# Token-wise norm factors spread by TensorE, and attention-out as three rounded products, in a two-block transformer layer pair

### What is the reference?

```python
def rms_norm(x, g):
    xf = x.astype(jnp.float32)
    y = xf * lax.rsqrt(jnp.mean(xf * xf, axis=-1, keepdims=True) + EPS)
    return (y * g.astype(jnp.float32)).astype(x.dtype)
...
h = rms_norm(x, attn_norm_g[l])
proj = jnp.matmul(h, w_in[l])          # conv, q, k, v, gates
conv_out = conformer_conv(u_conv, ...) # depthwise conv, layer_norm, silu
q = rms_norm(q, q_norm_g[l])
k = rms_norm(k, k_norm_g[l])
attn_out = diff_attention(q, k, v, lam, subln_g[l], lam_init)  # ends in rms_norm(o, subln_g) * (1 - lam_init)
merged = (gates[:, :, 0] * jnp.matmul(conv_out, w_conv_out[l])
          + gates[:, :, 1] * jnp.matmul(attn_out, w_attn_out[l]))
x = x + jnp.matmul(merged, w_out[l])
h2 = rms_norm(x, ffn_norm_g[l])
x = x + hierarchical_moe(h2, ...)      # 32 experts
# second block follows
```

### What was edited?

Three norms (key, convolution variance, attention result) sum their squares with the token on the partition: the squares are the stationary operand and a column or two of ones moves past, so the root and the reciprocal act on a few columns (32 for queries and keys together, 2, and 8). A function `spread` brings the factors back along the row: one TensorE product for each column of factors, with that column broadcast as the stationary operand and the identity moving. VectorE then multiplies by the factors out of PSUM. Queries and keys share one root and one reciprocal (`inverse_roots`), which moves ahead of the rest of gate unit 1; the key factors are spread after gate unit 0. Attention-out becomes three rounded products: ScalarE rounds `w_attn_out` in three pieces (into `hT`, where the normed rows lay, and into the two halves of `sq`, where the squares lay) and the attention result into the place of the values; VectorE writes the rests. The product is ordered in two groups of four output chunks, in each all of hi·hi, then lo·hi, then hi·lo.

```diff
@@ -126,7 +126,10 @@
         turn[b] += 1
         place[u] = (b, turn[b])
 
+    sums = {("on", 0): ("osum", 0), ("var", 0): ("vsum", 0)}
     for i, u in enumerate(uses):
+        if u in sums:
+            put(sums[u], i % 8)
         if u is not None:
             put(u, i % 8)
     last = [(len(uses) + i) % 8 for i in range(8)]
...
-        OUT_READY = [{a: len(OUT_HI[0]) * u + i + 1 for i, (a, _, _) in enumerate(OUT_HI[u])} for u in range(2)]
+        AO_HI = [(0, 2, parts["hT"]), (2, 3, parts["sq"][:, 1024:2048]), (3, 4, parts["sq"][:, 0:1024])]
+        AO_READY = {0: 1, 2: 2, 3: 3}
+        ao_hi = [part[:, 1024 * (kk - a):1024 * (kk - a) + 1024] for a, b, part in AO_HI for kk in range(a, b)]
+        attn_hi, attn_lo = parts["vtok"], parts["qko"][:, 8 * T:12 * T]
+        OUT_READY = [{a: len(AO_HI) + len(OUT_HI[0]) * u + i + 1 for i, (a, _, _) in enumerate(OUT_HI[u])} for u in range(2)]
...
@@ -804,19 +814,34 @@
                     linear(("gt", m), w, m % 4, hT)
 
             b = begin(pe, ("qn", 0))
-            pe.wait_ge(S["squares"], SQUARES["qn"] + 2)
-            for t in range(TT):
-                for h in range(4):
-                    mm = pe.matmul(b[:, 8 * t + 2 * h:8 * t + 2 * h + 2], sq[:, T * h + P * t:][:, 0:P], C("halves"),
-                                   start=True, stop=True)
+            for i, name in enumerate(("qn", "kn")):
+                pe.wait_ge(S["squares"], SQUARES[name] + 2)
+                for t in range(TT):
+                    for h in range(4):
+                        at = 16 * i + 8 * t + 2 * h
+                        mm = pe.matmul(b[:, at:at + 2], sq[:, 1024 * i + T * h + P * t:][:, 0:P], C("halves"),
+                                       start=True, stop=True)
             filled(mm, ("qn", 0))
-            for i in range(2):
-                b = begin(pe, ("kn", i))
-                pe.wait_ge(S["squares"], SQUARES["kn"] + i + 1)
-                filled(pe.matmul(b[:, :], C("blk64"), sq[:, 1024 + 512 * i:][:, 0:512], start=True, stop=True), ("kn", i))
+
+            def spread(use, factors):
+
+                b = begin(pe, use)
+                for at, r in factors:
+                    n = P // r.shape[1]
+                    for c in range(r.shape[1]):
+                        mm = pe.matmul(b[n * c:n * c + n, at:at + P], r[:, c:c + 1].broadcast_to([P, n]), ident,
+                                       start=True, stop=True)
+                filled(mm, use)
+
+            def key_factors():
+
+                pe.wait_ge(S["token_inv"], INVERSE["kn"])
+                for i in range(2):
+                    spread(("kn", i), [(T * h + P * t, k_root[:, 8 * t + 4 * i + 2 * h:][:, 0:2]) for h in range(2) for t in range(TT)])
 
             def block1_scores(h):
-                pe.wait_ge(S["qk_ready"], 2)
+                for i in range(2):
+                    copied(pe, ("kn", i))
                 for c in range(2):
                     scores(("s1", 2 * h + c),
                            [(a, b - a, qko[64 * c:64 * c + 64, h * T + t * P:h * T + t * P + P],
...
@@ -824,6 +849,7 @@
                             for t, (a, b) in enumerate(KEPT)])
 
             split_gates(0)
+            key_factors()
             split_gates(1)
             block1_scores(0)
             block1_scores(1)
...
@@ -837,8 +863,16 @@
                 mm = pe.matmul(b[:, 0:T], ones, big[:, (16 + c) * T:(17 + c) * T], start=(c == 0), stop=(c == 3))
             filled(mm, ("mu", 0))
             gates(13, 1)
-            norm_sum(("var", 0), sq[:, 1024:2048], 4)
-            gates(14, 2)
+            b = begin(pe, ("vsum", 0))
+            pe.wait_ge(S["squares"], SQUARES["var"] + 2)
+            for t in range(TT):
+                for c in range(4):
+                    mm = pe.matmul(b[:, t:t + 1], sq[:, 1024 + c * T + P * t:][:, 0:P], ones[:, 0:1], start=(c == 0), stop=(c == 3))
+            filled(mm, ("vsum", 0))
+            gates(14, 1)
+            pe.wait_ge(S["token_inv"], INVERSE["var"])
+            spread(("var", 0), [(P * t, var_r[:, t:t + 1]) for t in range(TT)])
+            gates(15, 1)
             freed.append(used[5])
             block1_scores(2)
             block1_scores(3)
...
@@ -864,11 +898,17 @@
                 scores(("o1", h), [(P * kt, T - P * kt, vtok[:, 512 * kt + P * h:][:, 0:P],
                                     sq[:, 512 * h + T * kt:][:, 0:T - P * kt], kt == 0, kt == 1) for kt in range(2)])
             linear(("co", 4), w_conv, 4, big[:, 16 * T:20 * T], 4)
+            b = begin(pe, ("osum", 0))
+            pe.wait_ge(S["squares"], SQUARES["on"] + 2)
+            for h in range(4):
+                for t in range(TT):
+                    mm = pe.matmul(b[:, 2 * h + t:2 * h + t + 1], sq[:, T * h + P * t:][:, 0:P], ones[:, 0:1], start=True, stop=True)
+            filled(mm, ("osum", 0))
+            linear(("co", 5), w_conv, 5, big[:, 16 * T:20 * T], 4)
+            pe.wait_ge(S["token_inv"], INVERSE["on"])
             for i in range(2):
-                b = begin(pe, ("on", i))
-                pe.wait_ge(S["squares"], SQUARES["on"] + i + 1)
-                filled(pe.matmul(b[:, :], ones, sq[:, 512 * i:512 * i + 512], start=True, stop=True), ("on", i))
-            for m in range(5, 8):
+                spread(("on", i), [(T * h + P * t, on_r[:, 4 * i + 2 * h + t:][:, 0:1]) for h in range(2) for t in range(TT)])
+            for m in range(6, 8):
                 linear(("co", m), w_conv, m, big[:, 16 * T:20 * T], 4)
             pe.wait_ge(S["mem_root"], 6)
             for i in range(4):
...
@@ -890,18 +930,24 @@
                 if k == 7:
                     filled(mm, ("kx", m))
 
-            w = u1024(pre_unit(pe, 1))
-            for half in range(2):
-                pe.wait_ge(S["attn_out"], half + 1)
-                for m in range(4):
-                    b = begin(pe, ("ao", m)) if half == 0 else bank[PLACE[("ao", m)][0]]
-                    for kk in (2 * half, 2 * half + 1):
-                        mm = pe.matmul(b[:, 0:T], w[:, kk, P * m:P * m + P], qko[:, (8 + kk) * T:(9 + kk) * T],
-                                       start=(kk == 0), stop=(kk == 3))
-                    if half:
-                        filled(mm, ("ao", m))
-            for m in range(4, 8):
-                linear(("ao", m), w, m, qko[:, 8 * T:12 * T], 4)
+            w_lo = u1024(ring_r[1])
+            for ms in (range(4), range(4, 8)):
+                for which, x in enumerate((attn_hi, attn_hi, attn_lo)):
+                    for kk in range(4):
+                        if ms[0] == 0:
+                            if which < 2 and kk in AO_READY:
+                                pe.wait_ge(S[("out_hi", "out_lo")[which]], AO_READY[kk])
+                            if which == 0 and kk % 2 == 0:
+                                pe.wait_ge(S["mrg_hi"], kk // 2 + 1)
+                            if which == 2 and kk % 2 == 0:
+                                pe.wait_ge(S["mrg_lo"], kk // 2 + 1)
+                        for m in ms:
+                            b = begin(pe, ("ao", m)) if (which, kk) == (0, 0) else bank[PLACE[("ao", m)][0]]
+                            w = w_lo[:, kk] if which == 1 else ao_hi[kk]
+                            mm = pe.matmul(b[:, 0:T], w[:, P * m:P * m + P], x[:, kk * T:kk * T + T],
+                                           start=(which == 0 and kk == 0), stop=(which == 2 and kk == 3))
+                            if (which, kk) == (2, 3):
+                                filled(mm, ("ao", m))
             freed += [used[1], used[QVP]]
             filled(pe.matmul(begin(pe, ("rb", 0))[:, 0:36], ones, W("b_r"), start=True, stop=True), ("rb", 0))
             wr = W("w_r").rearrange("p (k n) -> p k n", k=DC)
...
@@ -1522,9 +1567,7 @@
             for t in range(TT):
                 move(("v", t), vtok[:, 512 * t:512 * t + 512], 512)
             b = arrive(act, ("qn", 0))
-            emptied(act.activation(q_root, b[:, 0:16], ACT.Sqrt, bias=EPS, scale=1.0 / 64), ("qn", 0))
-            for i in range(2):
-                root(("kn", i))
+            emptied(act.activation(qk_root, b[:, 0:32], ACT.Sqrt, bias=EPS, scale=1.0 / 64), ("qn", 0))
             round_gates(2)
             gates(0, 4)
             gates(4, 4)
...
@@ -1535,11 +1578,20 @@
             square(big[:, 16 * T:20 * T], sq[:, 1024:2048], 1024)
             gates(13, 1)
             load_sqrt()
-            root(("var", 0))
+            b = arrive(act, ("vsum", 0))
+            emptied(act.activation(var_r, b[:, 0:2], ACT.Sqrt, bias=EPS, scale=1.0 / 512), ("vsum", 0))
             gates(14, 1)
             act.wait_ge(S["conv_z"], 4)
             signal(act.activation(sq[:, 1024:2048], big[:, 16 * T:20 * T], ACT.Sigmoid), "conv_sig")
             gates(15, 1)
+
+            def round_attn_out(i):
+
+                a, b, part = AO_HI[i]
+                signal(act.activation(part, ring[1][:, 1024 * a:1024 * b], ACT.Copy), "out_hi")
+
```

(80 more changed lines are left out.)

### What did one profiled run look like?

How to read it: one execution, slowest core, us unless ns; L and a number is a source line. 1 busy time by engine, 2 the same in 40 slices (tenths; PEclk the granted TensorE clock), 3 DMA queues, 4 the chain that set the end, 5 groups by cost and what they waited for, 6 DMA issues and landing times.

```text
span 1039.6 us, 14331 instructions
## 1 busy us (share of the span) xinstructions
PE 905.5 (87%) x6040; PEld 659.7 (63%) x6040; DVE 459.2 (44%) x806; ACT 352.4 (34%) x560; POOL 6.1 (1%) x13
## 2 busy tenths in 40 slices
PE   6999999999888957858676766999999989999997
PEld 6969978955246411413222231488999989999886
DVE  6799858511010010100101010198666676888852
ACT  5453474311010000100000010349565645656542
POOL 0000000000000000000000000000100000000000
PEclk9999999999899987978888896999999999999999
DMA  9775533989999999999999999972524245664551
GB/s 323 260 267 190 215 122 131 413 335 416 420 409 427 407 431 421 425 427 426 428 419 430 423 429 424 402 283 82 180 91 157 94 149 163 195 207 167 167 197 41
DMA packets 78333, 301.27 MB, mean 290 GB/s; under 512 B 4035, under 2 KB 30788, under 8 KB 62658
## 3 DMA queue, kind: packets, MB, share of 16 engines
q1 hardware_dynamic: 76624, 298.83, 73.1%
q10 hardware_dynamic: 1314, 1.07, 0.4%
q0 software_dynamic: 336, 0.53, 0.3%
HBM read 298.84 MB, written 1.05 MB: 288 GB/s over the span
## 4 chain that ended last, share of the span: by engine, by line
PE 57%; DMA 28%; DVE 8%; ACT 3%; SPq 1%; issue 1%; DVEq 0%; PEldq 0%; ACTq 0%
PE bank L1404 11%; DMA ring<-in_w_gate_e_dram 9%; DMA ring<-in_w_down_e_dram 8%; DMA ring<-in_w_up_e_dram 8%; PE bank L1071 7%; PE bank L1422 6%; PE bank L1295 3%; PE bank L1310 3%; PE bank L774 3%; PE bank L1129 3%; PE bank L683 2%; PE bank L710 2%; DVE big L1961 2%; DMA qvpr<-in_w_down_e_dram 2%; PE bank L1101 2%; PE bank L947 2%
## 5 line engine op out<-in xcount | busy, mean ns | idle before, releaser
L1071 PE MATMUL bank<-ring,big 128*32 128x512 f32 x768 | 163.9, 717 | 77.8 <-DMA ring<-in_w_up_e_dram 40.3
L1071 PEld LDWEIGHTS bank<-ring,big 128*32 128x32 f32 x768 | 38.9, 128 | 195.0 <-issue 91.1
L352 DVE TENSOR_TENSOR ring_parts<-ring,ring_parts 128x2048 fp32r<-128x2048 f32 (+1 forms) x54 | 118.8, 2248 | 37.1 <-ACT ring_parts L344 36.9
L344 ACT ACTIVATE ring_parts<-ring 128x2048 fp32r<-128x2048 f32 (+1 forms) x54 | 98.5, 1874 | 53.3 <-DMA ring<-in_w_up_dram 26.7
L1404 PE MATMUL bank<-mrg_parts,ring_parts 128*128 128x256 f32 x640 | 82.3, 281 | 0.0
L2248 DVE TENSOR_TENSOR xT<-bank,xT 128x512 f32<-128x512 f32 x32 | 22.1, 692 | 134.5 <-PE bank L1115 134.5
L1404 PEld LDWEIGHTS bank<-mrg_parts,ring_parts 128*128 128x128 f32 x640 | 78.5, 189 | 0.0
L2205 DVE TENSOR_TENSOR big<-big,const 128x128 f32<-128x128 f32 x14 | 3.5, 289 | 153.7 <-PE bank L1058 153.7
L1071 PE MATMUL bank<-hs,big 128*32 128x512 f32 x128 | 67.9, 683 | 0.0
L1101 PE MATMUL bank<-ring,big 128*32 128x512 f32 x336 | 46.0, 676 | 17.6 <-DMA ring<-in_w_down_e_dram 14.8
L1071 PE MATMUL bank<-qvpr,big 128*32 128x512 f32 x112 | 60.8, 695 | 0.6 <-DMA qvpr<-in_w_gate_e_dram 0.6
(11 more groups left out here) (417 smaller groups left out, 1623.4 us busy)
## 6 DMA issues: line engine op xcount, KB each, us to landing
ring<-in_w_up_e_dram SPq DMA_DIRECT2D x24, 2048.0 KB, 28.8
ring<-in_w_gate_e_dram SPq DMA_DIRECT2D x24, 2048.0 KB, 22.0
ring<-in_w_down_e_dram SPq DMA_DIRECT2D x17, 2048.0 KB, 21.1
ring<-in_w_in_dram SPq DMA_DIRECT2D x12, 2048.0 KB, 14.2
ring<-in_w_up_dram SPq DMA_DIRECT2D x22, 1024.0 KB, 7.3
ring<-in_w_down_e_dram SPq DMA_DIRECT2D x12, 1024.0 KB, 20.1
ring<-in_w_down_dram SPq DMA_DIRECT2D x5, 2048.0 KB, 8.2
ring<-in_w_out_dram SPq DMA_DIRECT2D x4, 2048.0 KB, 9.5
```

Source lines behind the costliest of these rows:

```text
L344: signal(act.activation(pairs[stage][u % 3][0][:, part], raws[stage][u % 3][:, part], ACT.Copy), stage + "_hi")
L352: signal(eng.tensor_tensor(lo[:, part], raws[stage][u % 3][:, part], hi[:, part].bitcast(F32), ALU.subtract), name)
L1071: mm = pe.matmul(bank[part][CAP * j:CAP * j + CAP, :], xeT[:, c, CAP * j:CAP * j + CAP], w[j][c], start=(c == 0), stop=(c == DC - 1))
```

### How fast was the old version?

| what | value |
|---|---|
| time, median of 3 runs | 1042.3 us (1041.31 to 1043.13) |
| profiled execution, span | 1039.6 us, 14331 instructions |
| TensorE (PE) busy | 905.5 us (87%) |
| VectorE (DVE) busy | 459.2 us (44%) |
| ScalarE (ACT) busy | 352.4 us (34%) |
| PE, DVE, ACT busy between 60 and 80 us | 20.00, 19.13, 14.28 |
| the same between 80 and 100 us | 20.00, 19.86, 5.65 |
| the same between 100 and 120 us | 19.80, 18.72, 9.12 |
| the same between 140 and 160 us | 18.07, 11.96, 16.20 |
| the same between 160 and 180 us | 19.11, 18.42, 7.71 |
| weight DMA from 240 to 260 us | 431 GB/s, all DMA engines busy |
| chain that ended last | PE 57%, DMA 28%, DVE 8%, ACT 3% |
| wide reciprocals on DVE, 128x512 | 4 of 3349 ns |

### Did it help?

Change in run time: +0.82%.

| | before | after |
|---|---|---|
| time, median of 5 runs | 1043.13 us (1041.31 to 1043.9) | 1051.78 us (1047.72 to 1055.34) |
| profiled execution's own time, span | 1042.3, 1039.6 us | 1055.34, 1053.5 us |
| instructions | 14331 | 14566 |
| PE, DVE, ACT busy | 905.5, 459.2, 352.4 us | 915.3, 450.5, 354.7 us |

The change made the kernel slower: ratio 1.0082, 95% interval 1.0062 to 1.0102, which is 8.6 us (6.5 to 10.6). The profiled execution of after is the slowest of its five, so its span overstates the loss; its single steps are what counts here.

What follows compares the result with a forecast made beforehand. TensorE is almost always busy, but VectorE arrives level with it at the convolution's mean, whose delay reaches the end whole. 7.2 + 0.5 + 1.6 - 3.5 = +5.8 us, rounded up to 6, gives 1048.3 us, between 1043.0 and 1052.0.

Steps and rivals of the forecast that it cites:

- the mechanism: Key norm: VectorE multiplies by factors TensorE spreads only after the first gate unit, so the convolution's mean slips by 7.2 us.
- a price that was too high: Key norm's spreading on TensorE: 16 float32 products priced at 1.78/8 = 0.22 us each.
- the sums by token: Key norm on TensorE: 8 products take 1.68 us, so 16 end near 77.4.
- gate unit 0 at 88.9: TensorE after the sums: 96 rounded products at 11.10/93 = 0.12 us, ending at 88.9.
- spreading the key factors: TensorE after gate unit 0: 16 float32 products at 0.22 us, ending at 92.5.
- the rests of gate unit 2 start at 93.3 us: VectorE, after the last key multiplication, estimated at another 0.8 us: start at 93.3 instead of 86.11.
- the mean slips by 7.2 us: Convolution's mean, behind the late gate rests: slips by 7.2 us to 125.2.
- TensorE waits about 4 us: At the convolution's mean: TensorE, 3.3 us later by its own work, waits about 4 us.
- the later parts: After the mean: variance +0.5 us, attention norm +1.6 us, attention-out 15.0 to 11.5, -3.5 us.
- a delay at the mean should reach the end whole: From mean to expert stage: its weight stream starts as TensorE frees slots, so a delay should reach the end whole.
- The way in which it could have ended on the other side: VectorE finds slack for late key factors; TensorE's work +1.9 us, about 3 us of waits gone: 1041 us; faster 0.08.
- The forecast's sum of costs on the busiest engine alone: TensorE's work only, in the strongest other way: 3.3 + 0.5 + 1.6 - 3.5 = +1.9 us.

### Why was the prediction right?

The forecast was 1048.3 us (1043.0 to 1052.0), slower with chance 0.82. Measured were 1051.78 against 1043.13 us, ratio 1.0082 (1.0062 to 1.0102): the direction was right, the time lies inside the range near its upper end, and the mechanism was the one named. That the single steps came so near is in part luck: a price that was too high stood in for half of a cost that was missing.

The main cause: VectorE multiplies the keys by factors that TensorE spreads only after the first gate unit, and everything behind that multiplication in VectorE's instruction stream (the rests of gate unit 2, then the last two convolution chunks) waits with it. In the profile VectorE stands still for 9.4 us there, and the convolution's mean starts 8.7 us later, at 126.64 instead of 117.97 us. About 2.9 us of the 8.7 are a second cause, a lower TensorE clock in the row of narrow sums and behind it: with eight of the sixteen sums moved behind the first gate chunk the granted clock stayed at 1.00 there, and the mean still came 5.8 us late, at 123.79 us, by the round trip alone.

In times: with only VectorE's order changed (rests and the first taps ahead of the multiplication; the reordered kernel below) the kernel took 1045.33 us, ratio 1.0021 (1.0008 to 1.0033), 6.4 us less than the changed kernel. Against the kernel with the sums moved apart (1049.23 us, ratio 1.0059, 1.0040 to 1.0078), whose profile kept the clock in that stretch as the reordered kernel's did, it is 3.9 us less. So by these medians VectorE's order makes 3.9 to 6.4 of the 8.6 us, its wait's effect on the clock behind the mean included; how much the clock of the sums adds in a usual execution is open. With the key norm undone and the rest of the change kept it took 1041.78 us, ratio 0.9985 (0.9975 to 0.9994); with the key norm's change alone on the old kernel 1051.35 us, ratio 1.0073 (1.0053 to 1.0092).

Point by point:

- Forecast: the sums by token end near 77.4 us, gate unit 0 at 88.9. At the full clock they ended at 77.44 and 88.91, in the reordered kernel. In the profiled execution of the change they ended at 78.41 and 92.18, because the granted clock fell to 1.2 GHz during the narrow sums: gate unit 0 took 13.78 instead of 11.47 us. This term, 3.3 us, was missing from the forecast.
- Forecast: spreading the key factors takes 16 products of 0.22 us, 3.5 us. It took 1.92 us, 0.12 us a product. The price came from products with 128 stationary columns; these have 64. It was oversized by 1.6 us and hid half of the missing clock term.
- Forecast: the rests of gate unit 2 start at 93.3 us, the mean slips by 7.2 us, TensorE waits about 4 us. Measured: 94.88, 8.7 us and 3.5 us. With the key norm alone, where the lower clock cost less, the rests started at 93.21 and the mean slipped by 7.0 us.
- Forecast for the later parts: +0.5 us for the variance, +1.6 for the attention norm, -3.5 for attention-out, together -1.4. With the key norm undone these parts measured -0.15% (-0.25 to -0.06), or -1.6 us. In that profile attention-out starts 2.8 us later behind the mean than before (forecast 2.1), takes 11.51 us (forecast 11.5) and ends 1.0 us earlier, 52.58 instead of 53.55 us behind the start of the mean's second half.
- Forecast: a delay at the mean should reach the end whole. It reached the expert stage with more added, both times by the clock: the wait at the mean lowered it once more, so that the mean's second half and the gate product behind it took 6.27 instead of 4.58 us, and from the sums after the output product to the expert stage it took 8.03 instead of 7.08 us, with the clock at 0.62 from 209 to 212 us. With the 0.8 us that the later parts gave back, the expert stage began 10.5 us late. The profiled execution was 13.0 us slower; the last 2.5 us were not traced.
- The way in which it could have ended on the other side, that VectorE finds slack for the late factors and some 3 us of further waits go, did not happen in the order given. The reordered kernel shows its first half: the mean is bounded by TensorE's own work and ends 1.6 us late (forecast 3.3, of which 1.6 was the oversized spreading). The 3 us are not seen: in the profile with the key norm undone, mean to output product took only 0.8 us less than before.

The size that failed is thus the clock, three times in one execution. The Trainium skill, "TensorE: Matmul & The Clock Gate", in Part 1, says of the slow start of a kernel that the same kernel shows different counts of slow matmuls from run to run. That start was not examined here; in mid-kernel the profiles show the like for one and the same sequence: sixteen narrow sums in a row, then gate unit 0, ran at 0.50 from 77 to 83 us in the changed kernel and at 1.00 in the reordered one. That fits a spread of 7.6 us among five runs of the change, where the kernel before had 2.6 (4.3 among nineteen), and the mean granted clock of each run: 0.935 at 1055.34 us, 0.939 at 1047.72 and 1047.94 us. But with one profile per kernel, how often each fall comes stays open, and so does whether splitting the row prevents it.

What the reordered kernel still loses, 0.21% or 2.2 us, its trace shows up to the expert stage: the mean ends 1.6 us late, the later parts give 0.8 us back, and from the sums after the output product to the expert stage it takes 8.05 instead of 7.08 us, with a granted clock of 0.72 from 200 to 206 us where the kernel before had 1.00. Together that is 1.8 us, and this profiled execution is 1.8 us slower than that of the kernel before (1044.09 and 1042.3 us).

### What carries over to other kernels?

When a cheap step on one engine is replaced by a round trip through another, look at where the answer stands in the other engine's queue and what stands behind the question in this engine's: here two wide reciprocals (3.3 us each) went, and a wait of 9.4 us came in front of 28 us of work that did not need the answer (the rests and the convolution; the score maxima between them, another 3.3 us, do need it). Put independent work between asking and using; moving two calls brought the time from 1051.78 to 1045.33 us. The forecast's sum of costs on the busiest engine alone came to +1.9 us and missed the point; follow the queue that arrives level with it.

### What did the runs show of the hardware?

- Products with 64 stationary columns that go to alternate halves of the output partitions ran at 1.92 us for 16 (128 columns moving, float32), 0.12 us each, against 1.78/8 = 0.22 us with 128 stationary columns. The Trainium skill, "TensorEngine Tiling (Array Packing)", Key Properties, says that different tiles of the array can load and multiply in parallel. The trace agrees in the rate; no run here separates the overlap from the shorter weight load (137 against 190 ns).
- Sixteen float32 products that move two columns each took 3.47 us at the full clock, 0.22 us each, as much as products that move 128 columns. In two of three profiled executions with the sixteen in one row the granted clock fell to the lower level (0.50 from 77 to 83 us in one, a mean of 0.68 and 0.76 over the same two stretches of 3 us in the other) within or right behind them, though TensorE shows as busy without a gap.
- A single wait of 3.5 us of TensorE was followed by the lower clock (0.50 from 128 to 131 us in the changed kernel) in all three kernels that have it: the 4 records of the mean behind the wait and the 16 behind those took 6.27 us together in each (1.13 + 5.14, 1.26 + 5.01, 2.08 + 4.19) instead of 4.58. In the kernel without the wait and in the two with one of 0.2 us the clock stayed at 1.00 there.
